# Other steps for a side reduction, and its loads two steps earlier, in a kernel of two transformer blocks

## What was changed

The tables that say which tile goes with which step are written out anew. In the short-convolution iterations the tiles move from steps 3-6, 8-14, 17, 21, 23-29 to steps 0-2, 4, 5, 8-10, 12, 13, 16, 17, 19, 20, 22, 25-27, 29, 30; the other three tables change in a few steps. `loads_at`, which put a tile's load two steps behind the step of its use in the order of the load queue, goes; the load now stands in the queue at the step of the same number, which is two steps earlier for the same step of use.

```diff
-    def tiles(*steps):
-        return {step: m for m, step in enumerate(steps)}
-
-    def loads_at(at, first=0):
-
-        return {first + step + 2: m for step, m in at.items()}
-
-    ADA_SC = tiles(3, 4, 5, 6, 8, 9, 10, 11, 12, 13, 14, 17, 21, 23, 24, 25, 26, 27, 28, 29)
-    ADA_SCOUT = tiles(0, 2, 4, 6, 8, 9)
-    ADA_WO = tiles(8, 9, 11, 12, 13, 16, 17, 18, 20, 21, 24, 25, 26, 27, 28, 29)
-    ADA_FF = tiles(0, 2, 4, 6, 8, 10, 12, 13)
+    ADA_SC = {0: 0, 1: 1, 2: 2, 4: 3, 5: 4, 8: 5, 9: 6, 10: 7, 12: 8, 13: 9,
+              16: 10, 17: 11, 19: 12, 20: 13, 22: 14, 25: 15, 26: 16, 27: 17, 29: 18, 30: 19}
+    ADA_SCOUT = {0: 0, 2: 1, 4: 2, 6: 3, 8: 4, 10: 5}
+    ADA_WO = {1: {0: 0, 1: 1, 3: 2, 4: 3, 6: 4}, 2: {0: 5, 1: 6, 2: 7, 4: 8, 5: 9, 6: 10}, 3: {0: 11, 1: 12, 3: 13, 4: 14, 6: 15}}
+    ADA_FF = {0: 0, 2: 1, 4: 2, 6: 3, 8: 4, 10: 5, 12: 6, 14: 7}
 ...
-            quads(Q_SC + 8 * j, 8, 20 * j, loads_at(ADA_SC))
+            quads(Q_SC + 8 * j, 8, 20 * j, ADA_SC)
 ...
-            quads(Q_SCOUT + 3 * i, 3, T_SCOUT + 6 * i, loads_at(ADA_SCOUT))
+            quads(Q_SCOUT + 3 * i, 3, T_SCOUT + 6 * i, ADA_SCOUT)
 ...
-            quads(Q_WO + 2 * i, 2, T_WO, loads_at(ADA_WO, -8 * i), late_ada)
+            quads(Q_WO + 2 * i, 2, T_WO, ADA_WO.get(i, {}), late_ada)
 ...
-            quads(Q_FF + 4 * i, 4, T_FF + 8 * i, loads_at(ADA_FF), late_ada)
+            quads(Q_FF + 4 * i, 4, T_FF + 8 * i, ADA_FF, late_ada)
 ...
-            walk(Q_WO + 2 * i, 8, split, beside(T_WO, ADA_WO, 8 * i, late_ada), pool=POOL_NONE)
+            walk(Q_WO + 2 * i, 8, split, beside(T_WO, ADA_WO.get(i, {}), ring=late_ada), pool=POOL_NONE)
```

## The program it belongs to

```python
def shortconv_layer(h, w_in, conv_w, w_out):
    gate_b, gate_c, u, z = jnp.split(h @ w_in, 4, axis=-1)
    y = gate_b * causal_depthwise_conv(gate_c * u, conv_w)
    return (y * jax.nn.silu(z)) @ w_out

def second_block(...):
    c_act = jax.nn.silu(c)
    mod = c_act @ w_ada[l] + b_ada[l]
    sh1, sc1, g1, sh2, sc2, g2 = [m[:, None, :] for m in jnp.split(mod, N_MOD, axis=-1)]
    h = rms_norm(x, norm_mix_g[l]) * (1.0 + sc1) + sh1
    proj = h @ w_in[l]
    ...
    x = x + g1 * (merged @ w_out[l])
    h2 = rms_norm(x, norm_mlp_g[l]) * (1.0 + sc2) + sh2
    x = x + g2 * (jnp.square(jax.nn.relu(h2 @ w_ff1[l])) @ w_ff2[l])
    return rms_norm(x, norm_final_g)
```

## Where the time went without the edit

| | |
|---|---|
| time, median of 3 runs | 3297.64 us (3296.43 to 3298.01) |
| the profiled execution's own time | 3297.64 us |
| its span in the trace | 3295.5 us |
| TensorE busy | 3061.1 us (93%) |
| VectorE busy | 2212.4 us (67%) |
| ScalarE busy | 1509.7 us (46%) |
| GpSimd busy | 472.2 us (14%) |
| tile reductions L1675 | x144 of 1219 ns (first buffers), x48 of 1674 ns (later buffers) |
| loads to landing, median | slab 3.5 us, tile 4.8 and 6.0 us |

### Its profile

The page is one execution under the profiler, slowest core; times in us unless marked ns, Lnnn a source line. Parts: engine busy times, 40 slices in busy tenths (PEclk is TensorE's granted clock), DMA queues, the critical chain, the costliest instruction groups (busy, mean ns, idle before and its releaser), DMA issues.

```text
span 3295.5 us, 52168 instructions
## 1 busy us (share of the span) xinstructions
PE 3061.1 (93%) x17478; PEld 2651.0 (80%) x17478; DVE 2212.4 (67%) x2993; ACT 1509.7 (46%) x2176; POOL 472.2 (14%) x200
## 2 busy tenths in 40 slices
PE   5999999999979999998968999998997999999997
PEld 4888888888867888887856878887886888888886
DVE  6666666666478888888766777775588854334355
ACT  2444444444434444444334665655543444444443
POOL 1111011111020000000000000000001444444443
PEclk9999999999989999999988999999998999999998
DMA  4443434443447877876844444445675775655554
GB/s 179 136 133 127 134 127 134 134 133 129 146 167 281 301 292 287 304 291 251 287 151 162 134 134 141 135 160 174 217 271 195 272 272 175 191 181 186 187 172 153
DMA packets 172237, 629.12 MB, mean 191 GB/s; under 512 B 19176, under 2 KB 20328, under 8 KB 171248
## 3 DMA queue, kind: packets, MB, share of 16 engines
q1 hardware_dynamic: 164592, 601.98, 52.9%
q10 hardware_dynamic: 7552, 25.91, 2.4%
HBM read 615.22 MB, written 12.60 MB: 191 GB/s over the span
## 4 chain that ended last, share of the span: by engine, by line
PE 56%; issue 29%; DVE 8%; ACT 4%; DMA 2%; DVEq 1%; SPq 0%; POOL 0%; ACTq 0%; POOLq 0%
PE gemm L515 34%; PE gemm L517 17%; ACT wh L907 2%; DVE wl L1389 2%; DMA raw<-in_stream 1%; PE side L618 1%; PE side L625 1%; PE side L630 1%; PE side L540 0%; DVE x L1427 0%; DVE fx L1394 0%; DVE cc L1394 0%; DVE macc L1407 0%; DVE nsq L1407 0%; DMA x<-in_x 0%
## 5 line engine op out<-in xcount | busy, mean ns | idle before, releaser
L515 PE MATMUL gemm<-xs,wh 128*128 128x512 f32 x5120 | 1871.9, 407 | 91.2 <-DVE wl L1389 17.3
L1389 DVE TENSOR_TENSOR wl<-raw,wh 128x1024 fp32r<-128x1024 f32 x799 | 1024.4, 1287 | 757.7 <-ACT wh L907 740.0
L907 ACT ACTIVATE wh<-raw 128x1024 fp32r<-128x1024 f32 x939 | 989.9, 1060 | 1132.9 <-PE gemm L517 1022.4
L517 PE MATMUL gemm<-xs,wl 128*128 128x256 f32 x5120 | 1439.5, 281 | 0.0
L515 PEld LDWEIGHTS gemm<-xs,wh 128*128 128x128 f32 x5120 | 969.9, 189 | 335.6 <-issue 40.9
L517 PEld LDWEIGHTS gemm<-xs,wl 128*128 128x128 f32 x5120 | 975.0, 190 | 3.1 <-issue 1.0
L515 PE MATMUL gemm<-hid,wh 128*128 128x512 f32 x2368 | 855.4, 403 | 31.7 <-DVE wl L1389 14.1
L517 PE MATMUL gemm<-hid,wl 128*128 128x256 f32 x2368 | 668.2, 282 | 0.0
L515 PEld LDWEIGHTS gemm<-hid,wh 128*128 128x128 f32 x2368 | 448.5, 189 | 151.6 <-issue 24.0
L517 PEld LDWEIGHTS gemm<-hid,wl 128*128 128x128 f32 x2368 | 448.2, 189 | 0.1
L1311 POOL TENSOR_TENSOR wl<-raw,wh 128x1024 fp32r<-128x1024 f32 x140 | 377.0, 2699 | 481.0 <-ACT wh L907 481.0
(11 more groups left out here) (359 smaller groups left out, 2065.1 us busy)
## 6 DMA issues: line engine op xcount, KB each, us to landing
raw<-in_stream SPq DMA_DIRECT2D x940, 512.0 KB, 3.5
ada_a<-in_ada SPq DMA_DIRECT2D x144, 512.0 KB, 4.8
ada_b<-in_ada SPq DMA_DIRECT2D x48, 512.0 KB, 6.0
stash<-stage ACTq DMA_DIRECT2D x12, 512.0 KB, 2.9
att<-stash ACTq DMA_DIRECT2D x8, 384.0 KB, 4.0
stash<-stA ACTq DMA_DIRECT2D x6, 512.0 KB, 5.3
x<-in_x SPq DMA_DIRECT2D x1, 2048.0 KB, 7.8
x<-in_x ACTq DMA_DIRECT2D x1, 2048.0 KB, 10.1
```

Of the source, the lines that this page charges most:

```text
L515: mm(G[n][:, :], wh[:, slot, at:at + P], xk, start=first, stop=False, skip_group_check=True)
L517: op = mm(G[n][:, T:2 * T], wl[:, slot, at:at + P], xk[:, 0:T], start=False, stop=last, skip_group_check=True)
L907: A(wh[:, slot, :], raw[:, slot, :], ACT.Copy).then_inc(hi_ready, 1)
L1389: tt(wl[:, slot, :], raw[:, slot, :], wh[:, slot, :].bitcast(F32), ALU.subtract).then_inc(lo_ready[slot], 1)
```

## Measured

New time over old: 1.0125, so slower.

| | before | after |
|---|---|---|
| time, median of 4 runs | 3297.03 us (3294.53 to 3298.01) | 3337.89 us (3334.56 to 3340.66) |
| ratio | | 1.0125, 95% interval 1.0107 to 1.0142 |
| profiled execution: time, span | 3297.64, 3295.5 us | 3348.22, 3346.2 us |
| TensorE busy | 3061.1 us | 3081.1 us |
| VectorE busy | 2212.4 us | 2211.3 us |

The change made the kernel slower by about 41 us. The profiled execution of after is longer than the timed ones, so the trace shows about 51 us to explain. VectorE works no longer than before, so the place of its work matters, not its amount.

The account below looks back on a forecast made before the run. TensorE was taken as the limit, waiting, apart from stage starts, only at group ends for VectorE's four adds. Third group +7 us, all else 0: 3297.6 + 7 = 3305 us, range 3295 to 3314.

Parts of the forecast that it names:

- The third group: Steps 16 to 23 of each shortconv iteration: two more tiles make VectorE's adds about 1.2 us later, six times, +7 us.
- what the change acts on: Ends of groups, where TensorE waits for VectorE's four adds: a moved tile costs time only if it delays those adds.
- the first group: First group of each shortconv iteration: five tiles for four, step 6 free; taken as 0, -3 to +7 us over the iterations.
- the other stages: Stages outside the shortconv iterations: they keep nearly their order, so 0.
- The rival: Shortconv iterations: third group keeps its 1.29 us wait, first group's waits vanish; about 3294 us, not slower; no separate chance given.

## Afterwards

### Why the prediction named the direction but missed the size

The forecast was 3305 us, +7, with a range of 3295 to 3314; measured were 3337.89 us, +41. **The main cause is the order of the load queue:** with the loads two steps earlier, tile loads wait for a buffer with slabs behind them. With the loads put back and the new steps kept, the kernel took 3311.94 us, only 0.38% more than before instead of 1.25%. With the early loads alone, at the old steps, it was 1.9% slower. The third group, on which the forecast of a slower kernel rested, does make it slower, but is the smaller part of the loss (12 us with its steps changed alone); the larger part came from terms that the prediction put at nothing.

- **Right: what the change acts on.** The prediction said that TensorE pays only where VectorE's adds come late at the end of a group. That is where the new waits are: 29 us of them in the profiled execution, 6.3 us at the ends of third groups, 14.0 us nearly all at the ends of first groups, 9.0 us in block two.
- **Right, in its wait: the third group.** Two tiles more than before (five for three) less 1.2 us of idle time were to make the adds 1.2 us later, six times, 7 us. The wait rose by 6.3 us, and by 6.7 us with those steps changed alone. But with those steps alone the kernel took 3312.55 us against 3300.18 us, 12 us more and not 7: behind five of the six waits, of 2.2 to 2.6 us, the clock stood at half for 3.4 us. The run with the loads put back lost as much, 0.38%.
- **Wrong: the first group, taken as 0.** The prediction saw that the earlier loads could hold back slabs, but priced that at 1.2 us an iteration at most and then put in nothing. The wait grew by 14 us over the iterations, 1.2 us of it behind the last fourth group. The step that failed is that the hold was not followed through in time. The tile for step 5 waits for the buffer of the tile of step 0; the queue comes to that load while VectorE is still in the iteration before, and step 0 comes after the work that ends that iteration. In the trace of the changed kernel the queue stood still for 10.5 us, the next slab went out some 10 us late, and ScalarE waited 6.12 us for it. Moving that one load behind two slabs took 6.9 us off the wait and about 12 us off the time; moving all loads back took 10.4 us off the wait. The other 3.6 us stayed with the new steps, so the tile more in that group was probably not free either.
- **Wrong: the other stages, taken as 0 because their steps hardly moved.** Their loads moved too. In block two's output product and feed-forward layer the waits grew from 2.0 to 11.0 us, and fell to 0.7 us with the loads back.
- **Missing: the granted clock.** The prediction priced a wait at its own length. At nine of the twelve waits of the iterations, of 1.9 to 3.3 us, the clock stood at its lower level, 1.2 GHz, for 3.4 or 6.8 us, and the same 3056 matmuls of the iterations took 559.2 us of busy time, not 542.7. In the profiled execution the clock costs 21 us over the whole span, beside 29 us of waits; in the timed ones, by their clocks of 0.973 to 0.975, about 4 to 11 us of the 41. Waits of the same order made by two added VectorE operations, with loads and tiles as before, lowered the clock too, and cost 21.5 us for 16.4 us more of that wait. The Trainium skill, TensorE: Matmul & The Clock Gate, section "HAM oscillation — how this bites in real kernels", tells of a like chain, a wait for data after which the matmuls start at the lower rate and again after each wait, and prices the throttled time at one half. The trace agrees that the clock falls behind the waits. It differs in that not every wait is followed by a drop: in the run with the added operations, with a wait of 2.7 to 3.5 us in each of six iterations, three had one, and behind the changed kernel's wait of 3.57 us in block two there was none. What decides it was not found out.
- **The rival, a third group that packs without loss and a first group without waits (3294 us),** did not come: no run with those steps had less wait in either group (by the rows before the change, whose first-group waits sum to 2.5 us, it would have been 3295 us).

### What to carry to other kernels

In a queue that issues in order, an earlier place for a load is not free prefetch: if it must wait for a buffer, all behind it waits, so ask when the instruction that frees the buffer really runs (here after the work at the end of an iteration), and put such a load behind what is needed sooner. Where the engine that feeds the matmuls is nearly full, count its work between two hard points (here the adds that free the banks), with what it already does there. And price a new TensorE wait of 2 to 3 us at more than its length, here 21.5 us for 16.4 us of waits and 12 us for 6.7: look at the granted clock of the few us behind such waits in the trace.

### What had not been expected of the hardware

Before, the third group's waits of about 1.3 us and the first group's of up to 0.7 us left the granted clock at 1.00 in those iterations. With waits of 1.8 to 3.3 us in their place it was 0.97 on average, and in the 3.7 us behind one of them 0.55. It is not the same in each run: with one load of each iteration put back, the six waits of 2.2 to 2.6 us at the ends of third groups have one such stretch among them, while five of six have one where only the third group's steps were changed. The executions of the changed kernel differ by this: of the five, the one of 3348.22 us had a clock of 0.970, the one of 3334.56 us had 0.975, and span times clock is 3246 to 3251 us in all five.
